# Order of two DMA issues, and the engine and place of the first row block's rotation, in a fused hybrid decoder layer

**Profile.** How to read it: one execution, slowest core, us unless ns; L and a number is a source line. 1 busy time by engine, 2 the same in 40 slices (tenths; PEclk the granted TensorE clock), 3 DMA queues, 4 the chain that set the end, 5 groups by cost and what they waited for, 6 DMA issues and landing times. The chain is left out here.

```text
span 3440.9 us, 46671 instructions
## 1 busy us (share of the span) xinstructions
PE 3241.5 (94%) x18176; PEld 2861.3 (83%) x18176; DVE 2249.4 (65%) x3721; ACT 1500.5 (44%) x2477; POOL 241.9 (7%) x400
## 2 busy tenths in 40 slices
PE   8999999999788799999979999997999999979998
PEld 8999999999666688888768888876988888868886
DVE  3466776888565676666777777778776765464445
ACT  3444545455354444343445444445454444333222
POOL 0000010000110100010110001011000000010000
PEclk9999999999899899999989999998999999989999
DMA  5434343434221322222422222134121111242233
GB/s 181 157 118 151 115 144 117 138 119 129 102 77 56 120 73 85 74 85 74 159 97 67 73 74 76 65 112 145 58 68 62 65 59 62 92 171 98 92 101 107
DMA packets 147501, 345.75 MB, mean 100 GB/s; under 512 B 15056, under 2 KB 35920, under 8 KB 145232
## 3 DMA queue, kind: packets, MB, share of 16 engines
q1 hardware_dynamic: 144976, 338.55, 29.4%
q10 hardware_dynamic: 2304, 4.20, 0.3%
HBM read 283.38 MB, written 59.31 MB: 100 GB/s over the span
## 5 line engine op out<-in xcount | busy, mean ns | idle before, releaser
L2018 PE MATMUL PJ_d<-h_hi,wd_hi 128*128 128x512 f32 (+1 forms) x1472 | 575.3, 391 | 13.8 <-DVE h_lo L1783 12.1
L2020 PE MATMUL PJ_d<-h_hi,wd_lo 128*128 128x512 f32 (+1 forms) x1472 | 563.5, 383 | 0.0
L2019 PE MATMUL PJ_d<-h_lo,wd_hi 128*128 128x512 f32 (+1 forms) x1472 | 562.4, 382 | 0.0
L1534 ACT ACTIVATE wd_hi<-wd_raw 128x512 fp32r<-128x512 f32 x568 | 345.7, 628 | 253.6 <-DMA wd_raw<-in_w_gu 160.8
L713 PE MATMUL PJ<-w_hi,h_hi 128*128 128x342 f32 (+1 forms) x1280 | 416.3, 325 | 5.9 <-DVE w_lo L539 5.9
L1778 DVE TENSOR_TENSOR wd_lo<-wd_raw,wd_hi 128x512 fp32r<-128x512 f32 x568 | 381.9, 690 | 47.0 <-ACT wd_hi L1534 44.2
L1529 ACT ACTIVATE pT<-SA 128x512 f32<-128x512 f32 (+3 forms) x320 | 156.5, 531 | 584.8 <-PE SA L1964 584.7
L714 PE MATMUL PJ<-w_lo,h_hi 128*128 128x342 f32 (+1 forms) x1280 | 409.4, 320 | 0.0
L715 PE MATMUL PJ<-w_hi,h_lo 128*128 128x342 f32 (+1 forms) x1280 | 409.3, 320 | 0.0
L1763 DVE CUSTOM_DVE_ANT_0 prob<-SA,bias 128x1024 f32<-128x1024 f32 (+7 forms) x192 | 170.1, 912 | 323.9 <-PE SA L1938 323.3
L2018 PEld LDWEIGHTS PJ_d<-h_hi,wd_hi 128*128 128x128 f32 x1472 | 279.5, 190 | 63.8 <-issue 11.8
(11 more groups left out here) (202 smaller groups left out, 5776.5 us busy)
## 6 DMA issues: line engine op xcount, KB each, us to landing
wd_raw<-in_w_gu SPq DMA_DIRECT2D x352, 256.0 KB, 3.0
wd_raw<-in_w_down SPq DMA_DIRECT2D x176, 256.0 KB, 2.6
w_raw<-in_w_in SPq DMA_DIRECT2D x40, 684.0 KB, 4.6
w_raw<-in_w_in SPq DMA_DIRECT2D x40, 676.0 KB, 4.5
row_h<-proj_d SPq DMA_DIRECT2D x16, 1024.0 KB, 6.7
proj_d<-stage SPq DMA_DIRECT2D x40, 342.0 KB, 4.5
proj_d<-stage SPq DMA_DIRECT2D x40, 338.0 KB, 5.0
x_d<-acc SPq DMA_DIRECT2D x24, 512.0 KB, 2.6
```

Of the source, the lines that this page charges most:

```text
L1534: s_.activation(w_hi[:, u % RING, :], w_raw[:, u % RING, :], ACT.Copy).then_inc(w_hi_ready, 1)
L2018: t.matmul(to[:, tok], w_hi[:, r, w], h_hi[:, c, tok], start=(c == 0 and part != 1), stop=False)
L2019: t.matmul(to[:, tok], w_hi[:, r, w], h_lo[:, c, tok], start=False, stop=False)
L2020: last = t.matmul(to[:, tok], w_lo[:, r, w], h_hi[:, c, tok], start=False, stop=(c == KD - 1 and part != 0))
```

**Timings so far.**

- median of three runs: 3442.69 us (3442.36 to 3442.88)
- the profiled execution's own time: 3442.69 us
- its span: 3440.9 us
- granted TensorE clock, mean: 0.972
- TensorE matmul busy: 3241.5 us (94%)
- VectorE busy: 2249.4 us (65%)
- ScalarE busy: 1500.5 us (44%)
- GpSimd busy: 241.9 us (7%)
- second stage begins: about 909.6 us

**Task.**

```python
h = rms_norm(x, norm_pre_mix[l])
proj = jnp.einsum('btd,de->bte', h, w_in[l])
q, k, v, qi, ki, wi, hq, hf, hi, hg = split_columns(proj)
q = partial_rope(q.reshape(B, T, ATT_HEADS, HEAD_DIM), pos)
k = partial_rope(k.reshape(B, T, ATT_KV_HEADS, HEAD_DIM), pos)
qi = partial_rope(qi.reshape(B, T, IDX_HEADS, IDX_DIM), pos)
ki = partial_rope(ki, pos)
att_out = dsa_attention(q, k, v, qi, ki, wi)
hg_out = hgrn2_mixer(hq, hf, hi, hg, hg_lower_bound, hg_out_norm[l], l)
...
```

**Modification.** In the loop of SyncE the load of the next weights is issued ahead of the loads of x tiles instead of behind them. The rotation of row block 0 leaves the end of the first stage and is done by VectorE at the beginning of the second stage, with `score` for its scratch; the copy of block 0's values into `V` moves from GpSimd to VectorE behind it. TensorE's first transposes of block 0 wait for both through the new semaphore `row0_ready`, which replaces `value0_ready`; SyncE and the first product with the values no longer wait for that one. GpSimd waits for the constants before it rotates block 1.

```diff
             for n in range(0, NPROD, 2):
+                if chunk_of(n) + 2 < NPROD // 4:
+                    load_w(chunk_of(n) + 2, n % 4 // 2)
                 for e in loaded_at.get(n, []):
                     load_x(e)
-                if chunk_of(n) + 2 < NPROD // 4:
-                    load_w(chunk_of(n) + 2, n % 4 // 2)
                 if n == 148:
...
                 new_state(b)
                 dense(slot_end(b, 7), slot_end(b, 8))
-            dve.wait_ge(kept.const_in, 2 * 16)
-            scratch = decay[:].rearrange("p a m t -> p (a m t)")[:, 0:4 * (KV + HEADS) * ROPE]
-            turned_rows(v, dve, link, kept, scratch.rearrange("p (n h d) -> p n h d", n=4, d=ROPE), 0)
             hgrn_half(NB - 1)
...
-                if b == 2:
-                    sp.wait_ge(value0_ready, 1)
                 sp.dma_start(row[:, b % 2, 0:HQ0], proj_d[b * P:(b + 1) * P, 0:HQ0]).then_inc(row_in[b % 2], 16)
...
-            g.tensor_copy(V[:, 0, :], row[:, 0, V0:V0 + KV * HD]).then_inc(value0_ready, 1)
+            pool.wait_ge(kept.const_in, 2 * 16)
             prep(1)
...
+            dve.wait_ge(kept.const_in, 2 * 16)
+            scratch = score[:, 0:4 * (KV + HEADS) * ROPE].rearrange("p (n h d) -> p n h d", n=4, d=ROPE)
+            turned_rows(v, dve, link, kept, scratch, 0)
+            v.tensor_copy(V[:, 0, :], row[:, 0, V0:V0 + KV * HD]).then_inc(row0_ready, 1)
             for key in openings(0):
                 low(key)
...
-                if b >= 1:
+                if b == 0:
+                    pe.wait_ge(row0_ready, 1)
+                else:
                     pe.wait_ge(rows_ready, b)
...
-                    if m == 0:
-                        pe.wait_ge(value0_ready, 1)
```

More of the change, by code:

```diff
@@ L1049, in mixer_phase @@
         iota_ready = sem("iota_ready")
-        rows_ready, value0_ready = sem("rows_ready"), sem("value0_ready")
+        rows_ready, row0_ready = sem("rows_ready"), sem("row0_ready")
         hi_out = sem("hi_out")
```

**After the run.** The edit cost 0.67% of the run time.

| | before | after |
|---|---|---|
| median | 3442.53 us (3440.43 to 3442.88, 4 runs) | 3464.63 us (3462.21 to 3467.51, 4 runs) |
| ratio to before, 95% interval | | 1.0067 (1.0052 to 1.0083) |
| span of the profiled execution | 3440.9 us | 3464.3 us |
| TensorE matmul busy | 3241.5 us | 3249.0 us |
| granted clock, mean | 0.972 | 0.969 |

The account below looks back on a forecast made before the run. The prediction took TensorE, busy for 94% of the span, to bound the kernel. It added 9 us for four late tiles and 2 us for the moved rotation, 11 us, giving 3453.5 us, range 3444 to 3463.

Parts of the forecast that it names:

- the direction: Whole kernel: slower by over 0.2%, chance 0.67; within 0.2% 0.29; faster by over 0.2% 0.04.
- the first cause: First stage, four changes of token slice: the fourth tile's load stands behind a waiting weight load; 9 us for the four.
- TensorE's waits are paid in full: Whole kernel, nearly all of the projection stage: TensorE is busy 94% of the span, so its waits lengthen the kernel fully.
- When the tile lands: Second change of token slice: load issued at about 401.5 us, 6 to 7 us with the weights, landing at about 408 us.
- The time that ScalarE stood still in front of the tile: Second change of token slice: ScalarE, working in order, stands still for 6 us and holds up exponentials TensorE needs next.
- What a late tile costs: Changes of token slice: TensorE waits about 3 us to turn the tile at the second; 9 us for all four.
- The rotation: Head of the attention stage: TensorE's first transposes wait for VectorE's 2.13 us of work and a copy; adds 2 us.
- The 0.5 us that came back: Attention stage: about 0.5 us returns because the wait for row block 1 is covered.
- The sum: Whole kernel: 9 us for the slice changes plus 2 us for the moved rotation, 11 us, giving 3453.5 us.

**Why the prediction had the direction and the first cause right, and the size wrong.**

**The main cause.** The change costs 22 us (ratio 1.0067), and 20 us of them come from one thing: each slice's fourth x tile is issued behind a weight load, and that load waits in the queue for VectorE's low half of the chunk before. At the second change of token slice the tile's load was issued at 411.24 us. In the kernel before it was issued at 390.74 us; with the 9.7 us of delay that the changed kernel has there already, that is 10.8 us sooner. With the queue order alone changed the kernel took 3459.4 us beside 3439.9 us; with only the fourth tiles put back ahead of the weights the full change took 3446.4 us beside 3440.0 us, and the four changes of slice (the switches) cost nothing.

**That TensorE's waits are paid in full: right.** In the first stage no part of the 20 us came back. In the second stage 1.3 us of 24.7 us came back. In the traces of two other kernels it was more, 4.3 us of 23.2 us with the queue order alone and 5.0 us of 19.2 us with ScalarE's square and VectorE's norm put behind their other work of the step; executions of one kernel differ by as much.

**When the tile lands: nearly right.** Forecast were 6 to 7 us for tile and weights together; at the four switches the late tile was squared 5.5, 5.7, 6.0 and 5.4 us after its issue. The time that ScalarE stood still in front of the tile, forecast at 6 us, was 7.5, 5.2, 5.0 and 1.8 us.

**What a late tile costs: the step that failed.** The forecast took TensorE's wait at the late tile's own turn, about 3 us at the second switch, and 9 us for all four. Measured were 9.0, 5.2, 3.9 and 1.9 us, 20 us. Two things were missing from that term.

The first is what stood behind the late tile. ScalarE and VectorE take their work in order, and ahead of the rounding and the remainder of the tile turned before stood the square and the norm of the late one. So the PSUM pair into which the older tile had been turned stayed unread, and TensorE waited for that pair: 8.98 us instead of 1.66 us at the first switch, for a matmul of the recurrence that has nothing to do with the late tile. The forecast did name the time that ScalarE stands still and that it would hold up exponentials which TensorE waits for, but gave this no price of its own; and it was not an exponential that held TensorE up at the first switch, but the unread older tile. With square and norm moved behind the eviction and the rounding, and the tile just as late, that wait was 1.59 us again, the tile's own turn waited 2.2 us, and the four switches cost 7.4 us. So the forecast of 9 us is near the price of the one wait that it had worked out, and the rest was not in it. That the wait forecast for the second switch, 3 us, came out at 2.80 us is in part luck: the last 1.2 us of it were for the remainder of the older tile. Nor do its numbers add up to 3 us as they stand: a tile that lands at 408 us and takes 5.3 us from square to the end of the norm is 4.4 us late for a turn at 408.93 us, and the rest was put down to a free VectorE. Measured from square to the end of the norm were 3.4 us. The Trainium skill, in "Perfetto Trace Analysis", section on the Tensor Engine Instruction, calls the execution queues of ScalarE, VectorE and GpSimd strictly first in, first out; this case's trace agrees for ScalarE, with the rounding of the older tile at 200.51 us behind the square at 199.13 us although that tile had been turned since about 193.9 us.

The second is the clock. Behind the waits of the first three switches the granted clock was 0.69, 0.79 and 0.96 where it was 1.00 in the kernel before, and the same work took 1.7, 2.2 and 1.5 us longer, 5.4 us of the 20 us. A clock of 0.69 over such a window is a mix of its two levels, 1.2 and 2.4 GHz. The forecast had no term for it.

**The rotation: right in mechanism, half its size.** Forecast were 2 us, from 2.13 us of VectorE's work and 0.5 us back. Measured with the rotation moved alone: beyond a first stage that ended 0.2 us late, first transposes 4.6 us and first scores 4.1 us later, and 3444.4 us beside 3439.9 us. The mis-sized term is the duration of the work: it was taken from a place where GpSimd was idle and moved to one where GpSimd rotates row block 1. Side by side VectorE's multiplication took 371 ns instead of 234 ns; with GpSimd held back it took 233 ns. The Trainium skill, in "SBUF — State Buffer", section "SBUF: two separate sides", says that a VectorE operation with two SBUF inputs and a GpSimd operation that reads SBUF take turns on one shared pair of ports, and that the one that starts second waits for the whole of the other. The runs agree for VectorE, whose multiplications took 0.14 us longer; that GpSimd ever waited does not show in its durations (342 ns beside VectorE, 344 ns alone). The 0.5 us that came back was forecast and measured (25.21 to 24.72 us late).

**What the forecast did not see at all:** 1 to 2 us before 140 us, in the four kernels whose first three tiles go behind the weights. With only the fourth tiles put back it was 1.8 us: TensorE's wait for a weight's low half grew from 3.1 to 3.9 us, because ScalarE waited 5.61 us instead of 4.86 us for two loads of rows that are now issued right behind an x tile, and the work behind that wait took 5.11 us at a granted clock of 0.50 instead of 4.05 us at 0.65. That the tile's transfer delays the rows was not tried apart.

**The sum.** 9 and 2 us on the 3442.7 us of the kernel before give 3453.7 us and not 3453.5 us, which changes nothing. The term of 9 us measured 20 us, that of 2 us measured 4 us, and 1 to 2 us were in no term.

**What to carry to other kernels.**

In a DMA queue that is issued in order, an entry that waits for a semaphore delays all behind it: put a load whose own condition is met early ahead of one whose condition is met late, and price a swap by the time of the later condition, not by the transfer. When an engine that works in order stands still, list all that it has behind the late item, and price the wait of whoever needs that; the consumer of the late item itself need not be the first to wait. Work that is moved off an idle end costs what it takes at its new place, beside what runs there, and here the duration from the old place was only a lower bound.

**What the runs showed of the hardware.**

- TensorE ran at a granted clock of 1.00 before the first switch, then waited 8.98 us, and over the next 5.96 us the clock was 0.69; the work took 5.96 us instead of 4.28 us. After a wait of 2.80 us at the second switch it was 0.79 over 16.6 us, which cost 2.2 us, and after one of 2.18 us at the third 0.96 over 45.8 us, which cost 1.5 us. In this kernel the clock added more than a third to the price of a wait: 5.4 us on 14.5 us.
- Of twelve short operations of VectorE with two inputs in SBUF, beside the same twelve on GpSimd, the multiplications took 371 ns at the median instead of 234 ns; GpSimd's took 342 ns, and 344 ns alone.
- A tile of 512 KB issued 0.4 us behind a weight load of 684 KB landed after 5.6 us at the median instead of 4.4 us; the weight load in front of it lost nothing (4.3 and 4.5 us).
